# Output projection in two column halves, first weights issued ahead of the setup

### What does this kernel compute?

```python
p = jnp.einsum('bsd,dc->bsc', x, w_in[l])
ua, va, za, xb, cb, bb, zb, ga, gb = jnp.split(p, splits, axis=-1)
ya = chunked_sgu(ua, va, ln_v_g[l], ln_v_b[l], w_s[l], b_s[l]) * jax.nn.silu(za)
yb = short_gated_conv(xb, cb, bb, conv_w[l], conv_b[l]) * jax.nn.silu(zb)
gate_a = jax.nn.sigmoid(ga + b_gate[l, :D_MODEL])
gate_b = jax.nn.sigmoid(gb + b_gate[l, D_MODEL:])
merged = (gate_a * jnp.einsum('bse,ed->bsd', ya, w_oa[l])
          + gate_b * jnp.einsum('bse,ed->bsd', yb, w_ob[l]))
out = jnp.einsum('bsd,de->bse', merged, w_out[l])
x = layer_norm(DN_ALPHA * x + out, ln_g[l], ln_b[l])
```

### What does the change do?

The output projection is done in two halves of 1024 columns. `WA`, the first half's weights, lies over `XT`; `WB`, the second half's, over `YA`. The first halves of the eight residual chunks (`YH`) lie over `YB`, the second halves (`Y2`) over slabs 1 and 2. All chunks are multiplied with `WA` first, then all with `WB`; the load of the next `XT` is recorded between the two. The output goes out in two halves on the SP queue. The first slab, all of `XT` and the second slab are issued ahead of the setup. In mixer B the bank for the two halo columns is bank 0 and not bank 7.

```diff
-    XY = [view(WR_O + (i + 1) * SLAB_B, 8192, F32) for i in range(3)]
+    WA = view(XT_O, 32768, BF16, "p (k n) -> p k n", k=KC)
+    WB = view(YAB_O, 32768, BF16, "p (k n) -> p k n", k=KC)
+    YH = [view(YAB_O + YA_B + i * 4096, 4096, F32) for i in range(NCH)]
+    Y2 = [view(WR_O + SLAB_B + i * 4096, 4096, F32) for i in range(4)]
...
+    issue_upto(0)
+    load_xT(0, [0, 1, 2, 3])
+    issue_upto(1)
 
     DMA("sp", PP, pp_d)
...
-        if p == 0:
-            issue_upto(0)
-            load_xT(0, [0, 1])
-            issue_upto(1)
-            load_xT(0, [2, 3])
-            issue_upto(2)
...
-                b = ring[0] % 7
+                b = 1 + ring[0] % 7
...
-                ph = ps[:, 7, j2 * 2:j2 * 2 + 2]
+                ph = ps[:, 0, j2 * 2:j2 * 2 + 2]
...
-        if p + 1 < NPASS:
-            load_xT(p + 1, [0, 1, 2, 3])
-        for n in range(4):
-            DMA("pool", WOUT[:, :, n * 512:(n + 1) * 512],
+        for n in range(2):
+            DMA("pool", WA[:, :, n * 512:(n + 1) * 512],
                 w_out_d[:, n * 512:(n + 1) * 512].rearrange("(k p) c -> p k c", p=128))
+        for n in range(2):
+            DMA("pool", WB[:, :, n * 512:(n + 1) * 512],
+                w_out_d[:, (2 + n) * 512:(3 + n) * 512].rearrange("(k p) c -> p k c", p=128))
+        for c in range(NCH):
+            r0 = p * PASS + c * 128
+            DMA("sp", YH[c], xtok_d[r0:r0 + 128, 0:1024])
         DMA("sp", LNG, bass.AP(lng_t, 0, [[0, 128], [1, D]]))
         DMA("sp", LNB, bass.AP(lnb_t, 0, [[0, 128], [1, D]]))
         issue_upto((p + 1) * SLABS_PER_PASS)
 
-        def d_base(c):
-            return 192 + (c % 2) * 64
-
-        def d_g(c):
-            xy = XY[c % 3]
-            tt(xy, xy, LNG, ALU.mult)
-
-        def d_tail(c):
+        def d_stats(c, n):
+            return STAT[:, 192 + c * 24 + n * 6:192 + c * 24 + (n + 1) * 6]
+
+        def d_evac(c, n, dst, W):
+            j = n % 2
+            po = ps[:, (c * 2 + j) % 8, :]
+            mm_group(po, [(MG[:, k, c * 128:(c + 1) * 128], W[:, k, j * 512:(j + 1) * 512]) for k in range(KC)])
+            blk = dst[:, j * 512:(j + 1) * 512]
+            stt(blk, blk, float(DN_ALPHA), po, ALU.mult, ALU.add)
+            st = d_stats(c, n)
+            DVE(lambda e, o=st, i=blk: e.bn_stats(out=o, in_=i), [blk], [st])
+
+        for c in range(NCH):
+            for n in range(2):
+                d_evac(c, n, YH[c], WA)
+        if p + 1 < NPASS:
+            load_xT(p + 1, [0, 1, 2, 3])
+
+        def d_gb(c):
+            tt(YH[c], YH[c], LNG[:, 0:1024], ALU.mult)
+            tt(YH[c], YH[c], LNB[:, 0:1024], ALU.add, eng=POOL)
+            tt(Y2[c % 4], Y2[c % 4], LNG[:, 1024:2048], ALU.mult)
+            tt(Y2[c % 4], Y2[c % 4], LNB[:, 1024:2048], ALU.add, eng=POOL)
+
+        def d_out(c):
             r0 = p * PASS + c * 128
-            xy = XY[c % 3]
-            tt(xy, xy, LNB, ALU.add, eng=POOL)
-            DMA("pool", out_d[r0:r0 + 128, :], xy)
+            DMA("sp", out_d[r0:r0 + 128, 0:1024], YH[c])
+            DMA("sp", out_d[r0:r0 + 128, 1024:2048], Y2[c % 4])
 
         for c in range(NCH):
             r0 = p * PASS + c * 128
-            xy = XY[c % 3]
-            so = d_base(c)
-            DMA("sp", xy, xtok_d[r0:r0 + 128, :])
-            for n in range(4):
-                po = ps[:, (c % 2) * 4 + n, :]
-                mm_group(po, [(MG[:, k, c * 128:(c + 1) * 128], WOUT[:, k, n * 512:(n + 1) * 512]) for k in range(KC)])
-                blk = xy[:, n * 512:(n + 1) * 512]
-                stt(blk, blk, float(DN_ALPHA), po, ALU.mult, ALU.add)
-                st = STAT[:, so + n * 6:so + (n + 1) * 6]
-                DVE(lambda e, o=st, i=blk: e.bn_stats(out=o, in_=i), [blk], [st])
-            mv = STAT[:, so + 32:so + 34]
-            sd = STAT[:, so + 48:so + 49]
-            rstd = STAT[:, so + 36:so + 37]
-            nmr = STAT[:, so + 37:so + 38]
-            DVE(lambda e, o=mv, i=STAT[:, so:so + 24]: e.bn_aggr(out=o, in_=i), [STAT[:, so:so + 24]], [mv])
-            act(sd, STAT[:, so + 33:so + 34], AF.Sqrt, bias=EPS_AP)
+            y2 = Y2[c % 4]
+            DMA("sp", y2, xtok_d[r0:r0 + 128, 1024:2048])
+            if c >= 2:
+                d_out(c - 2)
+            for n in range(2, 4):
+                d_evac(c, n, y2, WB)
+            so = 384 + (c % 2) * 32
+            mv = STAT[:, so:so + 2]
+            rstd = STAT[:, so + 4:so + 5]
+            nmr = STAT[:, so + 5:so + 6]
+            sd = STAT[:, so + 16:so + 17]
+            DVE(lambda e, o=mv, i=STAT[:, 192 + c * 24:192 + (c + 1) * 24]: e.bn_aggr(out=o, in_=i),
+                [STAT[:, 192 + c * 24:192 + (c + 1) * 24]], [mv])
+            act(sd, STAT[:, so + 1:so + 2], AF.Sqrt, bias=EPS_AP)
             DVE(lambda e, o=rstd, i=sd: e.reciprocal(out=o, in_=i), [sd], [rstd])
-            stt(nmr, STAT[:, so + 32:so + 33], -1.0, rstd, ALU.mult, ALU.mult)
-            act(xy, xy, AF.Identity, bias=nmr, scale=rstd)
+            stt(nmr, STAT[:, so:so + 1], -1.0, rstd, ALU.mult, ALU.mult)
+            act(YH[c], YH[c], AF.Identity, bias=nmr, scale=rstd)
+            act(y2, y2, AF.Identity, bias=nmr, scale=rstd)
             if c >= 1:
-                d_g(c - 1)
-                d_tail(c - 1)
-        d_g(NCH - 1)
-        d_tail(NCH - 1)
+                d_gb(c - 1)
+        d_gb(NCH - 1)
+        d_out(NCH - 2)
+        d_out(NCH - 1)
```

More of the change, by code:

```diff
@@ L332, in stt @@
             e.scalar_tensor_tensor(out=o, in0=a, scalar=s, in1=b, op0=op0, op1=op1), rd, [out])
[L334 to L353, removed]
     slab_reqs = []
@@ L390, in load_xT @@
                     xT_d[:, p * PASS + HALO + q * 256:p * PASS + HALO + (q + 1) * 256].rearrange("(k p) t -> p k t", p=128))
+    issue_upto(0)
+    load_xT(0, [0, 1, 2, 3])
+    issue_upto(1)
+    DMA("sp", PP, pp_d)
+    DMA("sp", S_WSF, wsT_d.rearrange("p (h t) -> p h t", h=8))
+    DMA("sp", S_BS, bass.AP(bs_t, 0, [[0, 128], [128, 8], [1, 128]]))
+    POOL(lambda e: e.affine_select(out=S_WSF, in_=S_WSF, pattern=[[0, 8], [1, 128]],
+                                   compare_op=ALU.is_ge, fill=0.0, base=0, channel_multiplier=-1),
+         [S_WSF], [S_WSF])
+    DVE(lambda e: e.memset(S_ONE, 1.0), [], [S_ONE])
+    NHALF = STAT[:, 128:136]
+    DVE(lambda e: e.memset(NHALF, -0.5), [], [NHALF])
+    EPS_AP = STAT[:, 144:145]
+    DVE(lambda e: e.memset(EPS_AP, LN_EPS), [], [EPS_AP])
+    DVE(lambda e: e.tensor_copy(out=WSB, in_=S_WSF), [S_WSF], [WSB])
+    for half in range(2):
+        o = ps[:, half, :]
+        r = S_WSF2[:, half * 512:(half + 1) * 512]
+        PE(lambda e, o=o, r=r: e.matmul(o, S_ONE, r, start=True, stop=True), [S_ONE, r], [o])
+    for dc in range(16):
+        h = dc // 2
+        rw = ps[:, h // 4, (h % 4) * 128:(h % 4 + 1) * 128]
+        stt(CC[:, dc, :], rw, pp_lnvb(dc), S_BS[:, h, :], ALU.mult, ALU.add)
     def xt_tok(k, t0, n):
@@ L471, in build_program @@
                 ws = wcb[:, :, j2 * 128:(j2 + 1) * 128]
-                ph = ps[:, 7, 4 + j2 * 2:4 + j2 * 2 + 2]
+                ph = ps[:, 0, 4 + j2 * 2:4 + j2 * 2 + 2]
                 mm_group(ph, [(ws[:, k, :], XT[:, k, XOFF - HALO:XOFF]) for k in range(KC)])
```

### What does the profiler show before the change?

How to read it: one execution, slowest core, us unless ns; L and a number is a source line. 1 busy time by engine, 2 the same in 40 slices (tenths; PEclk the granted TensorE clock), 3 DMA queues, 4 the chain that set the end, 5 groups by cost and what they waited for, 6 DMA issues and landing times.

```text
span 2956.1 us, 34955 instructions; the slowest of 8 cores (2927.6 to 2956.1 us)
## 1 busy us (share of the span) xinstructions
PE 2736.7 (93%) x14596; PEld 1351.9 (46%) x14596; DVE 764.0 (26%) x1380; ACT 428.7 (15%) x676; POOL 334.3 (11%) x245
## 2 busy tenths in 40 slices
PE   3999999999999999965979999999999999999486
PEld 2566544444444444432436655444444444444133
DVE  1334332222211111111524333223223111111134
ACT  0222211111110010000112222111111101011011
POOL 1111010000000000010331111000000000000014
PEclk7999999999999999987989999999999999999798
DMA  9666757776777677697376666566666665664743
GB/s 126 75 73 71 83 62 76 76 76 72 74 76 78 74 78 79 73 155 114 143 111 75 72 76 75 65 72 76 77 76 72 74 82 73 75 82 58 138 94 138
DMA packets 402059, 250.85 MB, mean 85 GB/s; under 512 B 3696, under 2 KB 397040, under 8 KB 397296
## 3 DMA queue, kind: packets, MB, share of 16 engines
q0 software_dynamic: 398592, 226.52, 64.7%
q1 hardware_dynamic: 3312, 22.09, 2.2%
HBM read 441.55 MB, written 16.78 MB: 155 GB/s over the span
## 4 chain that ended last, share of the span: by engine, by line
PE 90%; DMA 5%; another core or an unknown queue 1%; POOL 1%; ACT 1%; DVE 1%; issue 0%; POOLq 0%; SPq 0%; DVEq 0%; ACTq 0%
PE ps L302 90%; DMA arena<-w_out 3%; DMA arena<-xT 2%; POOL arena L318 1%; DMA arena<-w_in 1%; ACT L315 1%; PE ps L445 0%; DVE arena L332 0%; ACT arena L315 0%; DMA arena<-wsT 0%; POOL arena L297 0%; DVE arena L318 0%; POOL out L297 0%; DVE arena L565 0%
## 5 line engine op out<-in xcount | busy, mean ns | idle before, releaser
L302 PE MATMUL ps<-arena 128*128 128x512 bf16 (+2 forms) x14336 | 2721.0, 351 | 187.1 <-DMA arena<-w_out 111.2
L302 PEld LDWEIGHTS ps<-arena 128*128 128x128 bf16 x14336 | 1335.7, 98 | 1566.6 <-issue 230.0
L318 DVE TENSOR_TENSOR arena<-arena,ps 128x512 f32<-128x512 f32 (+1 forms) x288 | 181.1, 629 | 1167.0 <-PE ps L302 1163.7
L315 ACT ACTIVATE arena<-ps 128x512 f32<-128x512 f32 (+2 forms) x416 | 204.2, 499 | 1089.2 <-PE ps L302 1084.8
L318 DVE TENSOR_TENSOR arena<-arena 128x512 bf16<-128x512 f32 (+2 forms) x272 | 213.8, 786 | 529.9 <-ACT arena L315 516.0
L297 POOL DMA_DIRECT2D arena<-w_in x144 | 166.7, 1158 | 1558.1 <-PE ps L302 1344.8
L315 ACT ACTIVATE arena<-ps,arena 128x512 f32<-128x512 f32 x128 | 88.0, 687 | 732.7 <-PE ps L302 732.7
L315 ACT ACTIVATE arena<-arena 128x512 f32<-128x512 f32 (+1 forms) x96 | 90.3, 941 | 357.8 <-DVE arena L570 148.2
L332 DVE SCALAR_TENSOR_TENSOR arena<-arena 128x512 f32<-128x512 f32 (+1 forms) x144 | 98.7, 686 | 73.7 <-ACT arena L315 65.0
L318 POOL TENSOR_TENSOR arena<-arena 128x2048 f32<-128x2048 f32 x16 | 76.4, 4773 | 285.7 <-DVE arena L318 285.7
L332 DVE SCALAR_TENSOR_TENSOR arena<-arena,ps 128x512 f32<-128x512 f32 x64 | 43.9, 685 | 210.2 <-PE ps L302 196.2
(11 more groups left out here) (18 smaller groups left out, 57.6 us busy)
## 6 DMA issues: line engine op xcount, KB each, us to landing
arena<-w_in POOLq DMA_DIRECT2D x144, 1024.0 KB, 13.6
arena<-w_oa POOLq DMA_DIRECT2D x16, 1024.0 KB, 12.1
arena<-w_ob POOLq DMA_DIRECT2D x16, 1024.0 KB, 12.2
arena<-w_out POOLq DMA_DIRECT2D x8, 2048.0 KB, 52.5
arena<-xtok SPq DMA_DIRECT2D x16, 1024.0 KB, 5.7
out<-arena POOLq DMA_DIRECT2D x16, 1024.0 KB, 4.3
arena<-xT POOLq DMA_DIRECT2D x6, 1024.0 KB, 31.6
arena<-xT POOLq DMA_DIRECT2D x2, 1032.0 KB, 17.8
```

What stands on the lines that cost most here:

```text
L302: PE(lambda e, o=out, l=l, r=r, i=i, n=n: e.matmul(o, l, r, start=(i == 0), stop=(i == n - 1)), [l, r], [out])
L315: ACT(lambda e, o=out, i=in_, f=func, kw=kw: e.activation(out=o, in_=i, func=f, **kw), rd, [out])
L318: (eng or DVE)(lambda e, o=out, a=a, b=b, op=op: e.tensor_tensor(out=o, in0=a, in1=b, op=op), [a, b], [out])
```

### What were the times without the change?

| quantity | value |
|---|---|
| time, median of 3 | 2953.21 us (2948.95 to 3226.3) |
| profiled execution: time / span | 2957.67 / 2956.1 us |
| PE busy | 2736.7 us, 93% |
| DVE, ACT, POOL busy | 764.0, 428.7, 334.3 us |
| chain that ended last: PE / DMA | 90% / 5% |
| `w_out` load, 2048 KB each, issue to landing | 52.5 us median, 8 of them |
| `xT` load, 1024 KB each, issue to landing | 31.6 us median, 6 of them |

### What was expected?

TensorE was taken to set the end, its largest idle time, 111.2 us, being the wait for output weights. 2953 - 115 (stall and slow clock) - 8 (start) + 3 (lag) gave 2833 us, range 2810 to 2862 us.

### Faster or slower?

Change in run time: -3.9%.

The kernel after takes 0.9609 of the time before, with a 95% interval of 0.9588 to 0.963. Applied to the 2953.21 us that stand above this is 2838 us. Seven of its thirteen executions were lengthened by a lower granted clock on one die and are left out, as such executions are in all ratios here; the other six lie between 2832.25 and 2850.17 us. The profiled execution has a span of 2838.6 us, against 2956.1 us.

The account below looks back on a forecast made before the run.

Parts of the forecast that it names:

- stall and slow clock: Both output projection stages: 126 us beyond the matmuls' own time, of which about 110 to 120 us return, 115 in the sum.
- The next input: Before the output projection: the weights queue behind the next input and the end of both branches; no separate size given.
- The load's rate: First half of the output weights: 4 MB at 137 GB/s need about 30 us, started some 27 us before the projection.
- a wait of 3 us left, perhaps 10: Ahead of the output projection: some 3 us of wait for the first half's weights remain, perhaps 10.
- The lag of the second half: Projection's second half: VectorE and GpSimd work falls into 56 us with some room left; 3 us allowed for lag.
- The prediction's strongest rival: Projection loads crowd each other: 30 us wait per pass, 15 us lag, about 2900 us; chance of within 2% 0.04.
- The start: Start of the kernel: input loads no longer stand behind the setup, where the chain waits 45.28 us; 8 us gained.

### Why was the prediction right, and which terms were not?

**The main cause.** The kernel became 0.9609 times as long because TensorE no longer waits through the load of the output weights. Its waits for them fell from 111.2 to 17.5 us, and the two projection stages from 182.0 and 173.0 us to 121.2 and 118.0 us: 115.8 us in sum, nearly the whole difference of 117.5 us between the two spans. The prediction counted what 512 matmuls take at the pace of the undisturbed part of the stage (0.220 us each, 113 us in sum), took the rest of the two stages, 126 us, as stall and slow clock, and put down 115 us of it as gain. The mechanism was right: after the change a stage ran its 512 matmuls in one piece at a granted clock of 0.98. Within the term two small errors cancelled: in pass 1 the matmuls took 109.0 us and not 113, and the wait ahead of them was 9.0 us and not the 5 or 6 us that the forecast left.

**Neither part does it by itself.** In pass 1, where no next input is loaded, the stage took 173.0 us before, 166.0 us with the column halves alone (weights issued only when the branch projections had ended), 151.0 us with the early issue alone (each chunk taking all four blocks in turn), and 118.0 us with both. So alone they gain 7 and 22 us, and together 55. The other cores agree: the median wait of the eight for the output weights in pass 1 was 49.9 us before, 46.4 us with the halves alone, 37.4 us with the early issue alone, and 4.4 us with both (three of the eight didn't wait at all). The run with the halves alone issued its first quarter some 5 us later, measured from the start of the stage, than the kernel before did, so that the halves may be worth up to 12 us. The reason is seen in where TensorE stopped. With the halves alone it waited 43.3 us for the first quarter of the weights (512 columns) and 7.5 us for the second. With the early issue alone it waited 6.9 us for the first half, and then 25.3 and 4.3 us for the quarters of the second, after only two blocks. With both, the first half's 256 matmuls, about 55 us at 0.213 us each, cover the second half's landing, of which the last quarter came only some 7 us before it was needed.

**The next input was hardly an obstacle.** The prediction said that the weights had queued behind the next pass's input as well. The last pass loads no next input, and yet the weights were waited for 53.8 us there, against 57.4 us in pass 0, so that the input can have cost some 4 us. The rest is the time that the 8 MB of weights themselves took, issued together when the branch projections ended.

**The load's rate was over-estimated.** The prediction had the first half (4 MB) land in 30 us, at 137 GB/s, and a wait of 3 us left, perhaps 10. In pass 0 the two quarters landed 18.9 and 37.8 us after issue, and 4.19 MB over 37.8 us is 111 GB/s. The core as a whole moved 157 GB/s in that time, more than the 137 that the prediction took, but the weights didn't have it to themselves: of the 6.13 MB, 1.71 MB went over the SP queue, which loads the residual and the scale vectors. The waits were 8.5 and 9.0 us, within the 10 us that the prediction allowed, since the issue also came 30.6 us ahead of the stage and not 27.

**The lag of the second half was mis-sized: 3 us forecast, 18 us measured.** The prediction compared the work of VectorE and GpSimd with the 56 us of the second half and found room. There was room; what held it back was the order on a queue, as the run below shows. The SP queue issues the store of chunk c-2 ahead of the load of chunk c+1, and the store waits for GpSimd's add. The loop took 8.9 us per chunk against TensorE's 6.9. TensorE didn't notice it in the stage, as eight PSUM banks hold four chunks of two blocks, but the debt was paid at once afterwards: ScalarE came late to the next pass's first evacuations, and TensorE waited 20.4 us for it instead of 3.5, and 3.7 us less for its next slab. The time from one pass's last matmul to the next pass's second slab (the boundary) grew by 13.5 us, and the time from the last matmul to the end by 4.8 us. With the load alone recorded one chunk earlier the kernel took 0.9563 (0.954 to 0.9587) of the time before, 13 to 14 us less than with the change as it is. The loss at the end was gone (19.6 us, and 23.4 us before), and most of that at the boundary (36.9 us, and 33.9 us before). TensorE still waited 11.6 us for ScalarE there. The prediction's strongest rival was that the loads crowd each other, with 30 us of wait left in each pass and 15 us of lag. The waits didn't come. A lag of that size did, but its loop took 8.5 us per chunk in the last pass as well, where no next input is loaded, so that the input's traffic isn't its main cause. How much of the load's 5 to 6 us in this loop is crowding wasn't tried.

The Trainium skill, "DMA: Bandwidth & Descriptors", section "Anatomy of one DMA — SWDGE (gpsimd) path", says that DMA engines don't wait on semaphores and that any such wait happens on the issuing sequencer. The section is about GpSimd's queue; taken for the SP queue too, it means that a load recorded behind a waiting store isn't issued before the store. The trace of the changed kernel agrees: two loads of the residual were issued at 1402.74 and 1410.51 us, each 0.1 us after the two stores ahead of it, and over the run the queue waited 258.0 us for GpSimd in 32 pieces.

**A gain was missed: 12 us from the banks.** The prediction gave nothing to the renumbering of mixer B's banks. Before, the first matmul of mixer B waited 5.9 us in each pass for VectorE to empty bank 7; the waits list of before had it, in a line of 11.9 us. With the halo columns in bank 0 that wait is gone. With the banks alone put back the kernel took 0.9654 (0.9633 to 0.9675) of the time before, 13 us more than with the change.

**The start was about right: 8 us forecast.** The prediction gave 8 us to the input loads that no longer stand behind the setup. On the profiled cores mixer A's first mixing matmuls start at 92.12 instead of 102.36 us, and on the median of the eight cores at 92.0 instead of 100.2 us: 10 and 8 us. With the order at the start put back the median was 98.7 us. The time of that run, 0.9623 (0.9586 to 0.966), can't be told from the change's 0.9609, so that this term is shown by the traces and not by a time.

**The sum came out by luck as well as by reason.** Two misses of opposite sign, 15 us of lag too little and 12 us of banks left out, nearly cancelled in the forecast of 2833 us; 0.9609 of the time before is 2838 us.

### What carries over to other kernels?

If a load has to wait for the buffers of the stage that ends, split the load and the work that uses it: put the load's first part over the buffer that comes free first, and order the work so that this part alone feeds the engine until the rest has landed. Try each half of the idea on its own: of 53.8 us of stall in the last pass, the early issue without the order kept 36.4 us here, and the order without the early issue 50.9 us. And after cutting a stage into more and shorter chunks, go through each in-order DMA queue for loads that stand behind stores: here TensorE, with PSUM banks to spare, showed no gap inside the stage and waited 20.4 us at the next boundary.

### What did the runs show of the hardware?

- A 2048 KB quarter of weights, cast from float32 on its way in, took 19 to 20 us on GpSimd's queue, while all eight cores did the same and the SP queue moved 1.71 MB beside it. The window from the first issue to the second landing shows the DMA share (second number from the right) at 1.02:

```profile
1262.30:1301.30 39.00, 30.68 (x143) 13.70 (x140) 9.65 (x14) 0.39 (x1) 4.57 (x4) 0.92 1.02 157
```

- With the next input's load running, the stage's DMA share was 1.00 and the longest wait of VectorE for a residual was 10.0 us; in pass 1, with a share of 0.67, the longest was 5.0 us.
- The four quarters issued together before did not all land at the end: TensorE was released for the first 31.6 to 35.8 us after its wait began, and then stopped once more for each of the other three, for 5.8 to 8.6 us.
